# A hybrid decoder layer on 8 cores: two recurrence blocks ahead of the keys, constants in two transfers on SP's queue, fewer repeated bias rows, LayerNorm's rows spread by TensorE

## The chip, the cores and the metric

One Trainium2 chip, 8 cores, one launch. Each core runs the same program on its own 64 tokens and reads all that it needs from memory itself; nothing is exchanged. The metric is device time in microseconds of the slowest core, as the median of several runs.

## The reference

One layer over 512 tokens of width 2048, in float32:

```
q, k, v, g_attn, x_rnn, g_rnn, m_attn, m_rnn = split(x @ w_in)
attn  = softmax(q k^T / 8 + bias[t5_bucket(dist)], with a sink per head) v   # window 128, 16 heads, 4 kv heads
y_attn = (attn * silu(g_attn)) @ w_attn_out
c  = causal_depthwise_conv4(x_rnn) + conv_b
r, i = sigmoid(blockdiag(c, w_r) + b_r), sigmoid(blockdiag(c, w_i) + b_i)    # 16 blocks of 128 channels
log_a = -8 r softplus(-lam);  h[s] = exp(log_a) h[s-1] + sqrt(1 - exp(2 log_a)) i c
y_rnn = (h * silu(g_rnn)) @ w_rnn_out
out = (sigmoid(m_attn) y_attn + sigmoid(m_rnn) y_rnn) @ w_out
result = LayerNorm(2^0.25 x + out) * ln_g + ln_b
```

## The kernel before, in words

A core owns 64 tokens but needs `x_rnn` of all tokens up to its own, as the recurrence runs along the sequence. So it has a 512-token copy of `x`, transposed, as 16 k-tiles of 128 x 512 (`xt`), zero where the sequence has not begun.

**Precision.** Products over 512 tokens are made of float32 split in two parts (`hi`, a rounded copy that ScalarE writes, and `lo`, the rest, that VectorE writes): three matmuls for each k-tile (`recurrence_part`, L850 to L852; `recurrent_gates`, L897 to L899; `previous_keys`, L859 to L861). Products over the core's own 64 tokens are plain float32 (`own_unit`, L886; `own_keys`, L867): two matmuls on the two column halves of the array for each weight unit.

**Units.** All weights come as units of 128 x 1024 float32 (512 KB): 8 of x (two k-tiles each), 8 of k/v weights (`kv`), 2 for each of the 16 recurrence blocks (`wx`), 208 own units (q, gates, mixers, the two branch projections, the output projection). The list `STREAM` is the order in which SyncE (SP) issues them into a ring of 16 slots `raw` (L342); a slot is used again when its unit has been split or multiplied. When the last recurrence block has read `xt`, its place serves as 16 more slots, `raw_more`. `ITEMS` is TensorE's order.

**Steps.** `STEPS` is a table written by hand that every engine walks in program order. Steps `("A", u)`, u = 0 to 7: as x unit u lands, recurrence block 0 takes its two k-tiles (6 matmuls), then keys and values of that unit (6 matmuls over the 128 tokens before, L859 to L861, and 2 pairs for the own tokens, L867). Then for block t = 1 to 15 four steps: `(t, 0)` first half of block t (24 matmuls) and the gates of block t - 1, `(t, 1)` a batch of own units, `(t, 2)` second half, `(t, 3)` another batch (5 or 6 units, `BATCH`). Softmax and the attention products sit in steps (3, 1) to (5, 3). Steps `("T", i)`, i = 0 to 7: the rest. T0 has one unit, the gates of block 15 and the residual (L876); T1 the last units that need not wait for `h_own` of block 15; T2 and T3 those that do; T4 to T7 the output projection, with the transposes of `mixed` (L904).

**Recurrence of a block**, off TensorE: ScalarE and VectorE make the convolution (L416, L578) and split it, TensorE the gates, ScalarE sigmoids, exp, tanh and root (L435 to L452, each with a table load), VectorE the scan (L609) and `h_own` (L613, L616).

**Other transfers** are issued by GpSimd (POOL), L354 to L376: at the start the bias table, the one-hot rows, the identity (`ident`), the channel constants (`chan_sb`), sinks, `valid_sb` and `keep_sb`, the last four partly as one row read again for each partition; after step (A, 5) the bias rows of 16 heads, each written 64 times to memory (1024 KB, L365) and read back slanted (L368); after the attention LayerNorm's scale and shift, each row read again for 64 partitions (`ln_gb`, 4 times 256 KB, L375).

**Warm-up.** TensorE begins with `WARM_UP` = 5 float32 matmuls of 64 x 64 by 256 columns on zeros (L953).

## Time and profile before

| | us |
|---|---|
| median of 3 runs (lowest to highest) | 455.81 (455.12 to 456.51) |
| the profiled execution: its own time | 455.61 |
| its span, slowest core (core 6) | 453.8 |
| spans of the 8 cores | 449.2 to 453.8 |
| TensorE busy, share of the span | 433.7, 96% |
| memory traffic of a core | 140.46 MB, mean 309 GB/s |

A busy TensorE is not one at its peak. The sum of the prediction is made against the profiled execution, whose time is its span and 1.8 us around it; it lies 0.2 us under the median.

### The profile page before, as it was taken

To read this page: it belongs to the slowest core of one execution; us is meant where nothing else is said; L and a number is where in the kernel's file an instruction comes from. 1 tells how busy PE (TensorE), PEld (TensorE's weight loads), DVE (VectorE), ACT (ScalarE), POOL (GpSimd) and SP (SyncE) were. 2 spreads that over 40 slices of the span, in tenths; PEclk is the share of its full clock that TensorE was granted. 3 is DMA by queue.
4 is the path that set the end of the run, shared out by engine and by line. 5 is a ranking of instruction groups with operands and counts; after the bars stand their busy time and mean duration, and the time that the engine had idled before them with its cause. 6 is when DMAs were issued, how large, how long until landed. Compare 5 with 4: busy or idle time off the path is not lost.

```text
span 453.8 us, 5020 instructions; the slowest of 8 cores (449.2 to 453.8 us)
## 1 busy us (share of the span) xinstructions
PE 433.7 (96%) x1916; PEld 241.5 (53%) x1916; DVE 194.8 (43%) x300; ACT 210.8 (46%) x276; POOL 8.9 (2%) x19
## 2 busy tenths in 40 slices
PE   6599999999999999999999999999999999988993
PEld 3356655555555666565556555655565556542321
DVE  3486545453546244353535343525252525343003
ACT  3465445454755443545354645554545554670000
POOL 4000100000000001000000000000000000000000
PEclk9999999999999999999999999999999999998998
DMA  7999999999999999999999999999998989999991
GB/s 194 264 350 322 283 291 343 335 340 318 324 338 338 318 311 296 322 341 326 332 327 320 313 314 299 331 288 332 320 311 296 322 253 336 335 343 339 303 346 63
DMA packets 40887, 140.46 MB, mean 309 GB/s; under 512 B 4725, under 2 KB 6949, under 8 KB 40864
## 3 DMA queue, kind: packets, MB, share of 16 engines
q1 hardware_dynamic: 39744, 136.86, 91.6%
q0 software_dynamic: 1120, 3.29, 3.9%
q8 instruction: 15, 0.25, 0.2%
q14 instruction: 8, 0.07, 0.0%
HBM read 138.55 MB, written 1.57 MB: 309 GB/s over the span
## 4 chain that ended last, share of the span: by engine, by line
PE 78%; DMA 15%; DVE 2%; ACT 2%; SPq 1%; issue 1%; DVEq 0%
PE own_bank L886 30%; PE xr_bank L850 13%; PE xr_bank L851 12%; PE xr_bank L852 12%; DMA raw<-own_units 6%; PE misc L886 6%; DMA raw_more<-own_units 4%; DMA raw<-x_units 4%; PE gate_bank L897 2%; PE gate_bank L898 2%; PE gate_bank L899 2%; SPq L342 1%; PE misc L926 1%; DVE xt L561 1%; DVE kv_lo L566 1%
## 5 line engine op out<-in xcount | busy, mean ns | idle before, releaser
L886 PE MATMUL own_bank<-raw,x_own 128*64 128x512 f32 x512 | 115.4, 597 | 0.6 <-DMA raw<-own_units 0.6
L850 PE MATMUL xr_bank<-xt,wx_hi 128*128 128x512 f32 x256 | 105.1, 410 | 4.4 <-DVE xt L561 2.2
L851 PE MATMUL xr_bank<-xt,wx_hi 128*128 128x512 f32 x256 | 101.1, 395 | 0.0
L852 PE MATMUL xr_bank<-xt,wx_lo 128*128 128x512 f32 x256 | 100.9, 394 | 0.0
L850 PEld LDWEIGHTS xr_bank<-xt,wx_hi 128*128 128x128 f32 x256 | 48.3, 189 | 43.1 <-issue 29.0
L886 PEld LDWEIGHTS own_bank<-raw,x_own 128*64 128x64 f32 x512 | 34.5, 136 | 67.4 <-issue 65.8
L578 DVE SCALAR_TENSOR_TENSOR xc<-xr_bank,chan_sb,xc 128x511 f32<-128x511 f32 (+2 forms) x48 | 35.9, 748 | 57.0 <-ACT xc L416 55.9
L570 DVE TENSOR_TENSOR wx_lo<-raw,wx_hi 128x1024 fp32r<-128x1024 f32 x31 | 37.9, 1222 | 51.1 <-ACT wx_hi L408 51.0
L852 PEld LDWEIGHTS xr_bank<-xt,wx_lo 128*128 128x128 f32 x256 | 48.6, 190 | 10.9
L851 PEld LDWEIGHTS xr_bank<-xt,wx_hi 128*128 128x128 f32 x256 | 48.5, 190 | 8.8
L435 ACT ACTIVATE rec<-gate_bank,chan_sb 128x512 f32<-128x512 f32 x16 | 11.0, 688 | 87.9 <-PE gate_bank L899 87.9
L416 ACT ACTIVATE xc<-xr_bank,chan_sb 128x512 f32<-128x512 f32 x16 | 12.4, 776 | 73.5 <-PE xr_bank L852 67.7
L592 DVE TENSOR_TENSOR drive<-drive,xc 128x512 f32<-128x512 f32 x16 | 11.1, 692 | 75.5 <-ACT drive L436 75.5
L408 ACT ACTIVATE wx_hi<-raw 128x1024 fp32r<-128x1024 f32 x31 | 32.3, 1043 | 2.6 <-DMA raw<-wx_units 2.6
L886 PE MATMUL misc<-raw,h_own 128*64 128x512 f32 x120 | 28.9, 627 | 2.7 <-DVE h_own L616 2.7
L444 ACT ACT_TABLE_LOAD x16 | 20.5, 1283 | 1.5 <-DVE scales L646 1.3
L435 ACT ACT_TABLE_LOAD x16 | 20.5, 1283 | 0.3
L452 ACT ACT_TABLE_LOAD x16 | 20.5, 1283 | 0.3
L609 DVE TENSOR_TENSOR_SCAN norm<-rec,drive 128x512 f32<-128x512 f32 x16 | 19.6, 1225 | 1.7
L886 PEld LDWEIGHTS misc<-raw,h_own 128*64 128x64 f32 x120 | 8.4, 141 | 19.3 <-issue 15.8
L886 PE MATMUL own_bank<-raw,mixed_t 128*64 128x512 f32 x64 | 14.8, 597 | 0.7 <-DMA raw<-own_units 0.7
L886 PE MATMUL own_bank<-raw_more,mixed_t 128*64 128x512 f32 x64 | 14.7, 596 | 0.3 <-DMA raw_more<-own_units 0.3
(148 smaller groups left out, 377.1 us busy)
## 6 DMA issues: line engine op xcount, KB each, us to landing
raw<-own_units SPq DMA_DIRECT2D x190, 512.0 KB, 12.7
raw<-wx_units SPq DMA_DIRECT2D x31, 512.0 KB, 14.2
raw_more<-own_units SPq DMA_DIRECT2D x18, 512.0 KB, 17.5
raw<-kv_units SPq DMA_DIRECT2D x8, 512.0 KB, 17.9
raw<-x_units SPq DMA_DIRECT2D x7, 512.0 KB, 18.8
gate_raw<-gate_units SPq DMA_DIRECT2D x16, 128.0 KB, 15.7
bias_rows<-g_rnn POOLq DMA_DIRECT2D x1, 1024.0 KB, 13.9
ln_gb<-ln POOLq DMA_DIRECT2D x4, 256.0 KB, 10.6
```

The source lines that it names most:

```text
L408: A(wx_hi[:, h, :], raw_of(("wx", t, h)), ACT.Copy).then_inc(wx_hi_ready, 1)
L416: A(xc[:, t % 2, :], xr_bank[:, t % 2, :], ACT.Identity, scale=chan_sb[:, t, 3:4], bias=chan_sb[:, t, 4:5]).then_inc(conv_begun, 1)
L435: A(rec[:, t % NR, :], gate_bank[:, 0, :], ACT.Sigmoid, bias=chan_sb[:, t, 5:6]).then_inc(sig_r_ready, 1)
L444: A(decay_sq[:, :], rec[:, t % NR, :], ACT.Exp, scale=scales[:, 2, t:t + 1]).then_inc(decay_sq_ready, 1)
L452: A(norm[:, :], norm[:, :], ACT.Sqrt).then_inc(norm_ready, 1)
L570: V.tensor_tensor(wx_lo[:, h, :], raw_of(("wx", t, h)), wx_hi[:, h, :], ALU.subtract).then_inc(wx_lo_ready, 1)
L578: V.scalar_tensor_tensor(xc[:, t % 2, back:S], xr_bank[:, t % 2, 0:S - back], chan_sb[:, t, 3 - back:4 - back], xc[:, t % 2, back:S], ALU. ...
L609: V.tensor_tensor_scan(norm[:, :], rec[:, t % NR, :], drive[:, t % NR, :], 0.0, ALU.mult, ALU.add).then_inc(scan_done, 1)
L850: mm(bank, hi, xt[:, k, 0, :], start=(k == 0), stop=False)
L851: mm(bank, hi, xt[:, k, 1, :], start=False, stop=False)
L852: return mm(bank, lo, xt[:, k, 0, :], start=False, stop=(k == KT - 1))
L886: ins = mm(bank[rows], tokens[:, k, :], weights[:, CHUNK * n:CHUNK * n + CHUNK], start=(k == 0 and kind != "out"), stop=(k == last))
```

## The change

- **Order.** A's steps now hold no keys: each x unit serves blocks 0 and 1 (12 matmuls). Eight steps `("K", j)` follow, each with one kv unit; after every odd one come 3 own units of q (`AMONG_KEYS`). Blocks 2 to 15 keep their four steps. Block 1's split weights lie for this time where `kv_hi` and `kv_lo` lie (`split_of`). Convolution, gates and splitting of blocks 0 and 1 are spread over K's steps; sigmoids, exp and scan of block 0 stand in step (2, 0).
- **Constants.** POOL issues none at the start. They come in two transfers on SP's queue, `lasting_sb` (128 x 520 values, ahead of x unit 6) and `passing_sb` (128 x 216, ahead of kv unit 1, with the one-hot rows); rows that were repeated by the transfer now lie repeated in memory.
- **Bias rows.** Written 19 times instead of 64 (304 KB instead of 1024 KB), read back by 8 transfers of 16 partitions instead of 2 of 64. The mask is added in step (3, 1) instead of (2, 1).
- **Warm-up.** 9 matmuls instead of 5.
- **LayerNorm.** POOL loads the 4 rows of scale and shift and a choice matrix (20 KB) when block 15 is done; in T0 TensorE spreads them with 4 matmuls of 4 rows (`share_norm_rows`), and ScalarE copies them to `ln_gb`.
- **The last blocks.** 16 instead of 14 `rn` units stand ahead of block 15's steps, so 2 instead of 3 in step (15, 1) and 3 instead of 4 in T1.

```diff
-BEFORE += [(("rn", p), k) for p in range(2) for k in range(EARLY)]
-HELD = [(("rn", p), k) for p in range(2) for k in range(EARLY, KT - 2)]
-TAIL = {0: HELD[8:9], 1: HELD[9:-1], 2: [(("rn", 0), KT - 2), (("rn", 0), KT - 1)], 3: [HELD[-1], (("rn", 1), KT - 2)],
+BEFORE += [(("rn", p), k) for p in range(2) for k in range(HK)]
+HELD = [(("rn", p), k) for p in range(2) for k in range(HK, KT - 2)]
+TAIL = {0: HELD[7:8], 1: HELD[8:-1], 2: [(("rn", 0), KT - 2), (("rn", 0), KT - 1)], 3: [HELD[-1], (("rn", 1), KT - 2)],
...
+AMONG_KEYS = 3
+BATCHES = [("K", j) for j in range(1, XU, 2)] + [(t, j) for t in range(2, KT - 1) for j in (1, 3)]
+BATCH = {b: [BEFORE.pop(0) for _ in range(AMONG_KEYS)] for b in BATCHES[:XU // 2]}
...
+STEPS = [(c, u) for c in "AK" for u in range(XU)] + [(t, j) for t in range(2, KT) for j in range(4)] + [("T", i) for i in range(len(TAIL))]
...
-        WARM_UP = 5
+        WARM_UP = 9
...
+                if item == ("x", 6, 0):
+                    sp_eng.dma_start(lasting_sb[:, :], lasting).then_inc(lasting_landed, 16)
+                if item == ("kv", 1, 0):
+                    sp_eng.dma_start(passing_sb[:, :], passing).then_inc(passing_landed, 16)
+                    sp_eng.dma_start(one_hot_sb, one_hot).then_inc(passing_landed, 16)
...
+            pool.wait_ge(rows_copied, 1)
+            pool.dma_start(bias_rows_d, bias_rows.unsqueeze(1).broadcast_to([HEADS, REPEATS, SPAN])).then_inc(rows_stored, 16)
...
+            pool.wait_ge(items_done, DONE["rec", KT - 1, 1])
+            pool.dma_start(ln_rows, ln[:, 0:UNIT]).then_inc(last_landed, 16)
+            pool.dma_start(row_choice[:, :, :], ln[:, UNIT:].rearrange("p (n m) -> p n m", n=2)).then_inc(last_landed, 16)
...
+                    if c == 2:
+                        gate_sigmoids(0)
+                        decays(0)
+                        norm_root(0)
...
+                    for n in range(2):
+                        for p in range(2):
+                            act.wait_ge(norm_shared, 2 * n + p + 1)
+                            A(ln_gb[:, n, p, :], (xr_bank, gate_bank)[n][:, p, :], ACT.Copy).then_inc(norm_kept, 1)
...
+            def share_norm_rows():
+
+                pe.wait_ge(last_landed, 32)
+                pe.wait_ge(conv_tap, 3 * KT)
+                for n in range(2):
+                    if n == 1:
+                        pe.wait_ge(sig_i_ready, KT)
+                    for p in range(2):
+                        mm((xr_bank, gate_bank)[n][:, p, :], row_choice[:, n, :], ln_rows[:, p * CHUNK:p * CHUNK + CHUNK], start=True, stop=True
+                           ).then_inc(norm_shared, 1)
...
                     for k in range(UK * j, UK * j + UK):
-                        if k in (0, HK):
-                            pe.wait_ge(wx_lo_ready, 1 if k == 0 else wx_number(0, 1))
-                        elif k == UK:
-                            pe.wait_ge(wx_lo_ready, 2)
                         pe.wait_ge(x_lo_ready, x_number(k))
-                        recurrence_part(0, k)
+                        for t in range(2):
+                            if k in (0, UK, HK):
+                                pe.wait_ge(wx_lo_ready, t + (1 if k == 0 else 3 if k == UK else 5))
+                            ins = recurrence_part(t, k)
+                    ins.then_inc(items_done, 1)
+                    continue
```

The order on TensorE in the first steps, before: one x unit (6 matmuls of block 0), then its kv unit, then the next x unit.

```order
L953 MATMUL gate_bank<-g_rnn_t 64x256 x4
L850 MATMUL xr_bank<-xt,wx_hi 128x512 [waits x_lo_ready,wx_lo_ready]
...
L852 MATMUL xr_bank<-xt,wx_lo 128x512
L859 MATMUL misc<-kv_hi,xt 128x512 [waits kv_lo_ready]
...
L861 MATMUL misc<-kv_lo,xt 128x512
L867 MATMUL own_bank<-raw,x_own 64x512 x2
L850 MATMUL xr_bank<-xt,wx_hi 128x512 [waits x_lo_ready,wx_lo_ready]
```

And now (`kv_hi` and `kv_lo` hold block 1's weights here):

```order
L1018 MATMUL gate_bank<-g_rnn_t 64x256 x8
L904 MATMUL xr_bank<-xt,wx_hi 128x512 [waits wx_lo_ready,x_lo_ready]
...
L906 MATMUL xr_bank<-xt,wx_lo 128x512
L904 MATMUL xr_bank<-xt,kv_hi 128x512 [waits wx_lo_ready]
...
L906 MATMUL xr_bank<-xt,kv_lo 128x512
L904 MATMUL xr_bank<-xt,wx_hi 128x512 [waits x_lo_ready]
```

Nothing but x stands between one x unit's matmuls and the next one's; the keys have moved behind all eight.

TensorE in T0 and T1 now, after the gates of block 15 (before, the residual's last row is followed at once by units of `misc<-raw,h_own`, 5 of them ahead of the one that needs `h_own` of block 15):

```order
L930 MATMUL own_bank<-lasting_sb,x_own 64x128 x7
L951 MATMUL xr_bank<-z,row_choice 128x512 [waits conv_tap,last_landed]
L951 MATMUL xr_bank<-z,row_choice 128x512
L951 MATMUL gate_bank<-z,row_choice 128x512 [waits sig_i_ready]
L951 MATMUL gate_bank<-z,row_choice 128x512
L940 MATMUL misc<-raw,h_own 64x512 [waits raw_landed9,own_kept]
```

Four matmuls have come in, with a wait for a POOL transfer ahead of them, and 4 units stand behind them ahead of the one that needs block 15.

## Rows read from the trace of the kernel before

**Rows 1.** Page, parts 1, 2 and 5: busy time, 40 slices of 11.3 us, two groups.
```profile
PE 433.7 (96%) x1916; PEld 241.5 (53%) x1916; DVE 194.8 (43%) x300; ACT 210.8 (46%) x276; POOL 8.9 (2%) x19
...
GB/s 194 264 350 322 283 291 343 335 340 318 324 338 338 318 311 296 322 341 326 332 327 320 313 314 299 331 288 332 320 311 296 322 253 336 335 343 339 303 346 63
...
L570 DVE TENSOR_TENSOR wx_lo<-raw,wx_hi 128x1024 fp32r<-128x1024 f32 x31 | 37.9, 1222 | 51.1 <-ACT wx_hi L408 51.0
...
L435 ACT ACT_TABLE_LOAD x16 | 20.5, 1283 | 0.3
```
**Rows 2.** Windows: us, busy PE, PEld, DVE, ACT, POOL (count); granted clock, DMA share, GB/s.
```profile
60.00:376.00 316.00, 315.39 (x1422) 182.35 (x1420) 137.53 (x200) 162.54 (x218) 2.07 (x4) 1.00 0.98 319
...
376.00:400.00 24.00, 24.00 (x105) 13.62 (x102) 11.29 (x19) 12.58 (x16) 0.00 (x0) 1.00 1.00 330
400.00:425.00 25.00, 22.32 (x120) 8.62 (x121) 7.17 (x12) 7.60 (x10) 0.00 (x0) 0.93 1.01 338
```
**Rows 3.** Timeline of TensorE, first 30 us: start, length, instruction, idle before and releaser.
```profile
1.99 4.53 PE L953 MATMUL gate_bank<-g_rnn_t 64*64 64x256 f32 x10 [1.99 <-DVE g_rnn_t L721]
8.71 0.80 PE L850 MATMUL xr_bank<-xt,wx_hi 128*128 128x512 f32 x1 [2.19 <-DVE wx_lo L555]
...
14.09 0.80 PE L859 MATMUL misc<-kv_hi,xt 128*128 128x512 f32 x1 [2.45 <-DVE kv_lo L566]
...
20.43 0.49 PE L850 MATMUL xr_bank<-xt,wx_hi 128*128 128x512 f32 x1 [2.24 <-DVE xt L561]
...
23.71 0.60 PE L861 MATMUL misc<-kv_lo,xt 128*128 128x512 f32 x1
24.14 0.41 PE L859 MATMUL misc<-kv_hi,xt 128*128 128x512 f32 x1
...
25.95 0.50 PE L850 MATMUL xr_bank<-xt,wx_hi 128*128 128x512 f32 x1
...
28.91 1.08 PE L867 MATMUL own_bank<-raw,x_own 128*64 128x512 f32 x4
29.92 0.50 PE L850 MATMUL xr_bank<-xt,wx_hi 128*128 128x512 f32 x1
```
**Rows 4.** Timeline of ScalarE, first 20 us.
```profile
11.72 1.06 ACT L400 ACTIVATE kv_hi<-raw 128x1024 fp32r<-128x1024 f32 x1 [1.40 <-DMA raw<-kv_units]
17.84 1.06 ACT L393 ACTIVATE xt<-raw 128x1024 fp32r<-128x1024 f32 x1 [5.06 <-DMA raw<-x_units]
```
**Rows 5.** DMA, 0 to 20 us, slices of 0.5 us; POOL's queue: packets, MB, engines' share.
```profile
GB/s 0 0 0 0 119 283 51 4 49 117 49 211 298 314 374 417 425 407 391 359 316 152 95 38 66 174 103 156 235 149 244 310 271 287 312 328 344 363 324 328
...
q0 software_dynamic: 304, 0.41, 17.4%
```
**Rows 6.** DMA issues: KB of each, median us from issue to landing.
```profile
bias_rows<-g_rnn POOLq DMA_DIRECT2D x1, 1024.0 KB, 13.9
...
valid_sb<-key_valid POOLq DMA_DIRECT2D x1, 96.0 KB, 10.1
...
table_sb<-table POOLq DMA_DIRECT2D x1, 2.0 KB, 5.7
```
**Rows 7.** The chain that ended last, 394 to 454 us: start, length, what.
```profile
394.01 5.30 PE misc L886 x24
...
401.54 0.68 ACT drive L436
...
409.51 0.24 DVE h_own L616
...
425.33 19.74 DMA raw_more<-own_units
445.07 0.14 issue
```
**Rows 8.** Spans and clocks of two cores.
```profile
core 1: 453.0 us, clock 0.993
...
core 6: 453.8 us, clock 0.989
```
**Rows 9.** Core 1's timeline of TensorE, start of x unit 2.
```profile
24.79 0.50 PE L850 MATMUL xr_bank<-xt,wx_hi 128*128 128x512 f32 x1
```
**Rows 10.** Core 6, TensorE's only wait between 26 and 400 us.
```profile
62.37 1.08 PE L886 MATMUL own_bank<-raw,x_own 128*64 128x512 f32 x4 [0.61 <-DMA raw<-own_units]
```
**Rows 11.** VectorE, 82 to 108 us: the mask, and the first scores with bias.
```profile
83.50 1.75 DVE L758 TENSOR_TENSOR probs<-probs,valid_sb 128x1536 f32<-128x1536 f32 x1
...
106.34 0.95 DVE L652 SCALAR_TENSOR_TENSOR probs<-misc,probs 128x768 f32<-128x768 f32 x1
```
**Rows 12.** TensorE's timeline in T0 to T2.
```profile
402.65 4.46 PE L886 MATMUL misc<-raw,h_own 128*64 128x512 f32 x20
409.79 2.80 PE L886 MATMUL misc<-raw,h_own 128*64 128x512 f32 x6 [2.68 <-DVE h_own L616]
```
**Rows 13.** Window while the bias rows are stored.
```profile
46.00:52.00 6.00, 6.00 (x25) 3.80 (x24) 0.75 (x1) 1.57 (x3) 0.84 (x2) 1.00 0.99 260
```

More of the change, by code:

```diff
@@ L64 @@
     if c == "A":
-        if j == 0:
-            STREAM += [("x", 0, 0), ("wx", 0, 0), ("kv", 0, 0)]
-        else:
-            STREAM += [("x", j, 0), ("kv", j, 0)]
-        if j == XU // 2 - 2:
-            STREAM.append(("wx", 0, 1))
-        if j == XU - 1:
-            STREAM.append(("wx", 1, 0))
-        ITEMS.append(("first", j, 0))
+        STREAM.append(("x", j, 0))
+        if j in (0, XU // 2 - 1):
+            STREAM += [("wx", t, int(j > 0)) for t in range(2)]
+        ITEMS.append(("first", j, 0))
+    elif c == "K":
+        STREAM.append(("kv", j, 0))
+        if j == XU // 2:
+            STREAM.append(("wx", 2, 0))
+        ITEMS.append(("keys", j, 0))
+        if step in BATCHES:
+            STREAM += [("own", g, k) for g, k in BATCH[step]]
+            ITEMS += [("own", g, k) for g, k in BATCH[step]]
     elif c == "T":
@@ L143, in bank_turn, with hybrid_layer @@
     return n % 2, n // 2
-def hybrid_layer(nc, x_units, kv_units, wx_units, own_units, gate_units, chan, constants, one_hot,
-                 table, sinks, key_valid, keep, ln, out):
+def hybrid_layer(nc, x_units, kv_units, wx_units, own_units, gate_units, lasting, passing, one_hot,
+                 ln, out):
     with ExitStack() as ctx:
@@ L318, in slot_free @@
                 elif kind == "kv":
-                    sp_eng.wait_ge(items_done, DONE["first", a, 0])
+                    sp_eng.wait_ge(items_done, DONE["keys", a, 0])
                 else:
@@ L353, in _ @@
         def _(pool):
-            pool.dma_start(table_sb[0:BUCKETS, :], table).then_inc(table_landed, 16)
-            pool.dma_start(one_hot_sb, one_hot).then_inc(table_landed, 16)
-            pool.dma_start(ident[:, :, :], constants).then_inc(ident_landed, 16)
-            pool.dma_start(chan_sb[:, :, :], chan).then_inc(chan_landed, 16)
-            for half in range(2):
-                rows = slice(OWN * half, OWN * half + OWN)
-                pool.dma_start(neg_sinks[rows, :], sinks[half].partition_broadcast(OWN)).then_inc(small_landed, 16)
@@ L984, in _ @@
                     continue
[L986 removed]
+                if step == (2, 1):
                     turn_keys()
```

242 lines of the change are left out of this document (141 added, 101 removed).

## The prediction

> **What bounds the kernel now.** I read the page first: TensorE is busy 96% of the span, VectorE and ScalarE under half, and the memory traffic stands at 280 to 350 GB/s from the third slice on [rows 1]. Two resources are nearly full, so the question for each stage is which one waits. The windows answer it: from 60 to 376 us TensorE is busy 315.39 of 316 us at the full granted clock while the DMA engines move 319 GB/s; from 376 on, when TensorE's own-unit stages need more bytes per microsecond, they move 330 and 338 [rows 2]. So the middle belongs to TensorE, with a small reserve in the memory.
>
> At the end the chain of waits shows the other side: the last own unit is issued at 425.33 and lands at 445.07, and TensorE's last 4 matmul records hang on it [rows 7]. There the transfers set the end. But they are issued into slots that TensorE frees, so if TensorE comes earlier by some time through the whole middle, the queue of the tail fills earlier by the same time. What is saved ahead of 376 us moves the end; what is saved on TensorE behind it, hardly.
>
> The start is where time lies idle. TensorE's timeline shows four bursts with holes of 2.19, 2.45 and 2.24 us, and matmuls of 512 columns 0.43 us apart (1.2 GHz) until 24.14; from there the step falls to about half (2.4 GHz), after 3.7 us of unbroken work since 20.43 [rows 3]. One x unit with its keys takes 29.92 - 25.95 = 3.97 us at that pace. At 25.95 two had been done, so 25.95 - 7.94 = **18.0 us** had gone on core 6 without useful work at full pace.
>
> Why the last hole: ScalarE sat 5.06 us until x unit 1 landed, at 17.8, while kv unit 0 ahead of it had landed at 11.7 [rows 4]. The DMA rates say more: 300 to 425 GB/s from 6 to 10.5 us, then 38 to 235 for 4.5 us, then 244 and more again [rows 5]. In this stretch POOL's transfers are under way: they make up 0.41 MB of the 20 us but hold the engines 17.4% of them, and their 96 KB of repeated `valid_sb` rows take 10.1 us to land [rows 5, 6].
>
> **The change, part by part.** The profiled execution took 455.6 us for a span of 453.8; its 1.8 us outside I keep.
>
> *Start.* Nine warm-up matmuls at 4.53 / 5 = 0.91 us end at 1.99 + 8.15 = 10.1 [rows 3]; x unit 0's first pieces were ready at 8.71 and now need one piece more, so the warm-up decides. Then come 12 matmuls for x unit 0 instead of 6. At 0.43 us they take 5.1 us; if the clock rises after 3.7 us as before, 4.5. They end between 14.6 and 15.3, I take 14.9. When is x unit 1 ready? Its place in the queue is the fourth 512 KB, 2.10 MB. The rates sum to 2.09 MB at 10.5 us [rows 5], so it can't land before 10.5. Kv unit 0, the third, had its 1.57 MB at 9.0 and landed at 11.7, 2.7 us later; with the same lag x unit 1 lands at 13.2. Midway is 11.9, and 2.6 us for the splitting (17.8 to 20.43) give 14.5, ahead of 14.9. So TensorE does not wait. Twelve matmuls at full pace are (3.97 - 1.01) / 12 x 12 = 3.0 us [rows 3], 1.01 being the own pair from 28.91 to 29.92; so the loss is 14.9 - 3.0 = **11.9 us**; with landing at 13.2 it is 15.8 - 3.0 = 12.8, with a high clock from the first matmul x unit 1's 14.5 decides and it is 11.5. From then on an x unit gives 3.0 us of TensorE work per 512 KB, which take 1.6 us at 330 GB/s, so ScalarE (1.06 us a unit [rows 4]) and VectorE (1.22 [rows 1]) keep ahead too, also with the two wx units between.
>
> The slowest core need not be the same. Without its loss core 6 is 453.8 - 18.0 = 435.8; core 1 is 453.0 - (24.79 - 7.94) = 436.1 [rows 8, 9]. So the new span is 436.1 + 11.9 = 448.0, against 453.8: **-5.8**. The bounds are -6.2 and -4.9.
>
> The clock: the old warm-up of 4.53 us was followed by matmuls 0.43 apart, so 64 x 64 tiles on zeros did not raise it [rows 3], and I count the four more as delay, not as gain. The Trainium skill, TensorE: Matmul & The Clock Gate, section "Why this matters for your kernels", advises to warm up with matmuls before the work that counts; by it the matmuls from 10.1 on would run at the high level, which is the 11.5 above, 0.4 us less.
>
> *Constants on SP's queue.* 395 KB become 401 KB behind x unit 5; at 330 GB/s that is 1.3 us in a stage where the memory is ahead of TensorE: 0. The Trainium skill, DMA: Bandwidth & Descriptors, section "Rules for kernel authors", says that spreading transfers over SP, ACT and GpSimd does not help bandwidth because all run on the same 16 engines; it speaks against any gain from the queue itself, and the second rival prices it.
>
> *Keys' stage.* The matmuls are those of before. New waits: `kv_lo` of unit 1 needs 1.06 + 1.22 us after the last x matmul, kv unit 0 gives 2.5 us of cover: 0 to 0.3. In step (2, 0) ScalarE now has block 0's sigmoids, exp and root, three table loads of 1.28 [rows 1] and six functions of about 0.7, some 8 us, ahead of block 1's; following the order through (2, 2), the copy of q is ready about 0.4 us after TensorE asks for it in (2, 3). I take **+0.7**, between 0 and 2.
>
> *Bias rows.* 0.74 MB less to write, and TensorE's one wait in the middle, 0.61 us [rows 10], falls away: **-0.6**. The mask, 1.75 us, now stands ahead of the first scores in VectorE's order at step (3, 1) [rows 11]; the second scores wait for it behind 5.3 us of own units, so it is covered; without that cover it would cost 1.75.
>
> *LayerNorm.* Four matmuls of 512 columns: the warm-up's row gives 0.91 us for 256 columns at 1.2 GHz, the same cycles, so 3.6 us together (1.8 if they were like one tile of an own unit pair). They stand in T0, where before TensorE did 4.46 us of own units and then waited 2.68 for `h_own` of block 15 [rows 12]. Now 3.6 + 4 units of 5.30 / 6 = 0.88 (24 records, 4 a unit [rows 7]) = 7.1 us stand against the same 7.14: the hole is filled, 0. The clock falls after that hole (granted 0.93 in the window [rows 2]); without the hole up to 1.7 us of slow matmuls go, but the tail's transfers cover that: 0. ScalarE's four copies come after block 15's root and before the transposes. The 1.03 MB less from POOL lie in the middle, where no one waited.
>
> Sum: 436.1 + 11.9 + 0.7 - 0.6 = 448.1, that is -5.7, and 455.6 - 5.7 = 449.9; with the 0.2 us by which the median lies higher, **450.1 us**.
>
> **Rivals.**
> 1. *The memory becomes the bound in the keys' stage.* TensorE would end K at about 11.9 + 23.7 + 32.7 = 68.3 us, and 34 units, constants, the store and its read, 19.6 MB, must have come. At 319 GB/s after 10.5 us 20.5 MB have; at the 283 to 291 of the fifth and sixth slices [rows 1] only 18.6, and 1.0 MB is 3.1 us: 453.2. Against it: those slices held the store of 1 MB, with 260 GB/s [rows 13]. Signs: TensorE waits for `raw<-own_units` from 50 to 100 us.
> 2. *POOL's small rows cost only their bytes.* Then x unit 1 lands 0.39 MB / 0.33 = 1.2 us earlier than 17.8 and TensorE starts it at 19.2 with 3.0 us of work done and 3.7 us at half pace again: 19.2 - 3.0 + 1.9 = 18.1 lost, as before; 455.9. Against it: the rate's hole is far larger than 0.4 MB.
> 3. *The LayerNorm rows land late.* POOL issues at 394.0 on the old scale; TensorE asks at 402.65, 8.6 us later [rows 7, 12]. POOL's transfers took 5.7 (2 KB) to 13.9 us [rows 6]; at 13.9 plus 0.7 for the second issue all units behind wait 6.0 us, of which the tail's transfers hide about 3: 453.1. For 2 KB the nearest row is 5.7, no wait.
> 4. *Slower: the x units come no earlier and nothing fills the wait.* Keys were what TensorE did between x units. If the slow stretch comes from the memory's start itself, x unit 1 lands at 17.8 plus 0.9 for two more issues ahead, TensorE starts it at 21.3 and again at half pace: 21.3 - 3.0 + 1.9 = 20.2, +2.2 on core 6, 457.9. It decides from a landing after 18.2 on. Against it: POOL's share of the engines just then.
>
> **How the numbers follow.** Forecast 0.69; rivals 0.12, 0.07, 0.08, 0.04. A measurement of this kernel can tell about 0.3% from no change. Faster by more: forecast, rivals 1 and 3, 0.89. Within: rival 2, 0.07. Slower: rival 4, 0.04. The range goes from 447.3 (all bounds of the start low, waits 0, and the cores closer together) to 453.9, which takes in rivals 1 and 3; outside lie rivals 2 and 4 and some 0.06 of the low side.
>
> **What would show it.** Right: TensorE without a hole over 1 us from 10.1 us on, x unit 1 landed before 14 us, rates without the dip after 10.5; the first K matmuls near 36 us; T0's four matmuls without a DMA wait and less than 1 us ahead of the unit that needs block 15; the last matmuls still paced by transfers. Wrong: a wait for x unit 1 after 16 us, DMA waits between 50 and 100 us, a wait of several us at `last_landed`, or a TensorE that is early at 390 and an end that is not, which would mean that the tail's transfers do not move with it.

## The result and the profile after

The changed kernel takes 454.22 us (median of 10 runs), the kernel before on the same chip 456.30 (10 runs): ratio **0.9941**, 95% interval 0.9917 to 0.9964. It is faster by 0.4 to 0.8%, some 2 to 3 us where 5.7 were forecast, and 454.22 lies just above the forecast's range. Medians here and below are of all executions, while ratios leave out those in a slower state that any of these kernels can show, of which the changed kernel had two in ten (476.93 and 476.21); the other eight have a median of 453.58, just inside the range of 447.3 to 453.9.

The page of the profiled execution (453.08 us), parts 1, 3 and 4: busy time, which answers to [rows 1], the queues, and the chain that ended last:

```profile
span 451.3 us, 5056 instructions; the slowest of 8 cores (446.9 to 451.3 us)
PE 439.0 (97%) x1932; PEld 244.3 (54%) x1932; DVE 195.1 (43%) x300; ACT 213.1 (47%) x281; POOL 6.2 (1%) x15
...
q1 hardware_dynamic: 40220, 137.27, 93.2%
q0 software_dynamic: 544, 1.12, 1.0%
...
PE 88%; DMA 5%; ACT 3%; DVE 2%; issue 1%; DVEq 0%; ACTq 0%
```

POOL's queue fell from 3.9 to 1.0% of the engines' time, TensorE is one point busier. Now the start, TensorE's timeline on core 4, which with core 0 is the slowest:

```profile
1.99 7.94 PE L1018 MATMUL gate_bank<-g_rnn_t 64*64 64x256 f32 x18 [1.99 <-DVE g_rnn_t L766]
9.86 0.79 PE L904 MATMUL xr_bank<-xt,wx_hi 128*128 128x512 f32 x1
...
13.86 0.50 PE L904 MATMUL xr_bank<-xt,kv_hi 128*128 128x512 f32 x1
14.21 0.39 PE L905 MATMUL xr_bank<-xt,kv_hi 128*128 128x512 f32 x1
14.43 0.39 PE L906 MATMUL xr_bank<-xt,kv_lo 128*128 128x512 f32 x1
14.66 0.40 PE L904 MATMUL xr_bank<-xt,wx_hi 128*128 128x512 f32 x1
```

No hole is left where [rows 3] had three of over 2 us; x unit 1 begins at 14.66 with nothing waited for (forecast 14.9; 14.2 to 15.2 on the eight cores). Over the eight cores TensorE's idle time from the warm-up's first matmul to 40 us fell from 6.1 to 0.2 us (means of their timelines), and the first real matmul moved from 8.5 to 9.9. The start did what was forecast. Then, on core 4, TensorE's timeline at three places behind it:

```profile
87.65 0.66 PE L969 MATMUL misc<-lasting_sb,g_rnn 128*128 128x128 f32 x4 [2.30 <-DVE g_rnn L854]
88.23 4.49 PE L940 MATMUL own_bank<-raw,x_own 128*64 128x512 f32 x12
...
270.18 1.08 PE L940 MATMUL own_bank<-raw,attn_t 128*64 128x512 f32 x4
272.09 3.65 PE L940 MATMUL own_bank<-raw,attn_t 128*64 128x512 f32 x16 [0.83 <-ACT sig_ma L491]
...
401.79 1.98 PE L951 MATMUL xr_bank<-z,row_choice 4*128 4x512 f32 x4
403.61 1.88 PE L951 MATMUL gate_bank<-z,row_choice 4*128 4x512 f32 x4
405.41 7.93 PE L940 MATMUL misc<-raw,h_own 128*64 128x512 f32 x28
```

First, the transposes of q in step (2, 3) wait 2.30 us (0.4 to 2.3 by core, mean 1.5), and 12 matmul records behind them take 4.49 us where others take 2.7: the granted clock is at half, 1.2 GHz, for 3.4 us. In this profile it fell there on core 4 alone; cores 0 and 6 waited 2.3 us too and kept it. Over the profiles of all runs, 15 of the 30 cores that waited 2.2 to 2.4 us at this place had the fall, so such a wait may bring it and need not. Second, 0.83 us on every core ahead of the second unit of at 1. Third, the LayerNorm matmuls take 3.6 us and fill the hole as forecast, but 7 own units behind them take 7.93 us, 1.13 each instead of 0.88, though TensorE was never idle there. Windows of core 4 tell where that is (columns as in [rows 2]):

```profile
400.00:404.00 4.00, 4.00 (x37) 2.65 (x38) 0.69 (x1) 3.97 (x6) 0.00 (x0) 1.00 1.01 367
404.00:412.00 8.00, 8.00 (x28) 2.52 (x28) 3.25 (x6) 4.38 (x7) 0.00 (x0) 0.79 1.02 333
412.00:425.00 13.00, 13.00 (x66) 4.47 (x64) 2.44 (x4) 1.20 (x2) 0.00 (x0) 1.00 0.97 326
```

On core 4 the granted clock is whole while the four matmuls run and 0.79 in the window behind them. It fell on all eight cores, to half for 3.4 us on six of them and for 6.8 us on cores 0 and 5; on cores 0, 5 and 6 it fell while the four matmuls were still running.

Why q is late is seen on ScalarE's timeline of core 4, with the chain's own piece for the same unit above it:

```profile
44.94 24.07 DMA raw<-wx_units
```

```profile
69.03 1.06 ACT L433 ACTIVATE wx_hi<-raw 128x1024 fp32r<-128x1024 f32 x1 [2.96 <-DMA raw<-wx_units]
70.11 1.28 ACT L460 ACT_TABLE_LOAD   x1
...
82.40 0.71 ACT L472 ACTIVATE norm<-rec,scales 128x512 f32<-128x512 f32 x1
83.01 0.71 ACT L473 ACTIVATE rec<-rec,scales 128x512 f32<-128x512 f32 x1
83.62 1.04 ACT L433 ACTIVATE wx_hi<-raw 128x1024 fp32r<-128x1024 f32 x1
```

The second wx unit of block 2, issued at 44.94, lands 24 us later, and ScalarE waits 2.96 us for it (1.0 to 3.3 on the eight cores) with both blocks' sigmoids and decays queued behind. From 70.11 to 84.7 it has no idle time. VectorE waits for the end of that row (3.52 us at L615, which splits the next wx unit), and its copy of q stands behind. TensorE needs that copy before it can turn q.

### The profile page after: what moved, and what is told of

Its sections match the earlier page's. It is cut to its first block, busy times and chain, and to the rows that moved or that the text cites. A ratio compares the mean times of both kernels' runs of the same rounds, so it can differ in the third digit from the quotient of the medians.

```text
span 451.3 us, 5056 instructions; the slowest of 8 cores (446.9 to 451.3 us)
## 1 busy us (share of the span) xinstructions
PE 439.0 (97%) x1932; PEld 244.3 (54%) x1932; DVE 195.1 (43%) x300; ACT 213.1 (47%) x281; POOL 6.2 (1%) x15
## 4 chain that ended last, share of the span: by engine, by line
PE 88%; DMA 5%; ACT 3%; DVE 2%; issue 1%; DVEq 0%; ACTq 0%
PE own_bank L940 31%; PE xr_bank L904 14%; PE xr_bank L905 12%; PE xr_bank L906 12%; PE misc L940 7%; DMA raw<-wx_units 5%; PE gate_bank L1018 2%; PE gate_bank L962 1%; PE gate_bank L963 1%; PE gate_bank L964 1%; PE misc L991 1%; ACT L469 1%; ACT L460 1%; PE gate_bank L951 0%; PE own_bank L921 0%
## 5 line engine op out<-in xcount | busy, mean ns | idle before, releaser
L904 PE MATMUL xr_bank<-xt,wx_hi 128*128 128x512 f32 x240 | 97.6, 406 | 0.0
L905 PE MATMUL xr_bank<-xt,wx_hi 128*128 128x512 f32 x240 | 94.4, 393 | 0.0
L906 PE MATMUL xr_bank<-xt,wx_lo 128*128 128x512 f32 x240 | 94.1, 392 | 0.0
L904 PEld LDWEIGHTS xr_bank<-xt,wx_hi 128*128 128x128 f32 x240 | 45.2, 188 | 31.3 <-issue 22.1
L615 DVE TENSOR_TENSOR wx_lo<-raw,wx_hi 128x1024 fp32r<-128x1024 f32 x29 | 35.4, 1222 | 49.6 <-ACT wx_hi L433 49.6
L623 DVE SCALAR_TENSOR_TENSOR xc<-xr_bank,lasting_sb,xc 128x511 f32<-128x511 f32 (+2 forms) x48 | 35.9, 748 | 47.6 <-ACT xc L441 46.5
L906 PEld LDWEIGHTS xr_bank<-xt,wx_lo 128*128 128x128 f32 x240 | 45.3, 189 | 10.1
L460 ACT ACTIVATE rec<-gate_bank,lasting_sb 128x512 f32<-128x512 f32 x16 | 11.0, 687 | 83.0 <-PE gate_bank L964 82.9
L905 PEld LDWEIGHTS xr_bank<-xt,wx_hi 128*128 128x128 f32 x240 | 45.4, 189 | 8.5
L441 ACT ACTIVATE xc<-xr_bank,lasting_sb 128x512 f32<-128x512 f32 x16 | 12.4, 774 | 61.0 <-PE xr_bank L906 61.0
L940 PE MATMUL misc<-raw,h_own 128*64 128x512 f32 x128 | 31.9, 648 | 0.0
L654 DVE TENSOR_TENSOR_SCAN norm<-rec,drive 128x512 f32<-128x512 f32 x16 | 19.6, 1225 | 1.6
L425 ACT ACTIVATE kv_hi<-raw 128x1024 fp32r<-128x1024 f32 x8 | 8.5, 1061 | 18.6 <-DMA raw<-kv_units 9.1
L940 PE MATMUL own_bank<-raw,attn_t 128*64 128x512 f32 x64 | 14.8, 598 | 0.8 <-ACT sig_ma L491 0.8
## 6 DMA issues: line engine op xcount, KB each, us to landing
raw_more<-own_units SPq DMA_DIRECT2D x16, 512.0 KB, 14.2
raw<-kv_units SPq DMA_DIRECT2D x8, 512.0 KB, 17.3
```

Of the source, the lines that this page charges most:

```text
L441: A(xc[:, t % 2, :], xr_bank[:, t % 2, :], ACT.Identity, scale=chan_sb[:, t, 3:4], bias=chan_sb[:, t, 4:5]).then_inc(conv_begun, 1)
L460: A(rec[:, t % NR, :], gate_bank[:, 0, :], ACT.Sigmoid, bias=chan_sb[:, t, 5:6]).then_inc(sig_r_ready, 1)
L615: V.tensor_tensor(lo[:, h, :], raw_of(("wx", t, h)), hi[:, h, :], ALU.subtract).then_inc(wx_lo_ready, 1)
L623: V.scalar_tensor_tensor(xc[:, t % 2, back:S], xr_bank[:, t % 2, 0:S - back], chan_sb[:, t, 3 - back:4 - back], xc[:, t % 2, back:S], ALU. ...
L654: V.tensor_tensor_scan(norm[:, :], rec[:, t % NR, :], drive[:, t % NR, :], 0.0, ALU.mult, ALU.add).then_inc(scan_done, 1)
L904: mm(bank, hi, xt[:, k, 0, :], start=(k == 0), stop=False)
```

## The experiments

All times are medians. Each stands beside the kernel before on its own chip, and the chips differ (459.8 us on the first, 456.8 to 457.2 on the others), so ratios are compared, or medians of one chip. "Idle" and "lost to the clock" are sums from TensorE's timelines and the granted clock, as means of the eight cores.

**The changed kernel once more** (`after_again`), on the chip of seven of the others.

> The changed kernel once more, unedited, as the one that the others of this chip stand against. Expected of its trace, as in its first one: wait ahead of the q matmuls in step (2, 3) 0.4 to 2.3 us by core, 0.83 us at about 272 us on all cores, the granted clock at half level for over 3 us behind the LayerNorm matmuls on most cores. Ratio to the kernel before 0.985 to 0.995.

454.31 us, ratio 0.9935 (0.9912 to 0.9958). Idle 1.7 us from 40 to 100 us, 0.83 at 272, 1.9 lost to the clock from 376 to 440. The half level around the LayerNorm matmuls came on seven of the eight cores here, not on core 0.

**q turned later** (`q_turn_late`).

```diff
-                if step == (ATT - 1, 3):
-                    pe.wait_ge(*read_of(("q", 0)))
-                    turn_blocks(misc[:, 0, :], q_tok).then_inc(q_turned, 1)
...
                 for g, k in (TAIL[j] if c == "T" else BATCH[step]):
...
+                if step == (ATT - 1, 3):
+                    pe.wait_ge(*read_of(("q", 0)))
+                    turn_blocks(misc[:, 0, :], q_tok).then_inc(q_turned, 1)
```

> The changed kernel with one edit: TensorE turns q in step (2, 3) behind that step's 6 own units instead of ahead of them. My theory (a late copy of q costs the wait and then the clock): the wait ahead of the 4 turning matmuls, 0.4 to 2.3 us by core, is gone because 5.3 us of own units cover it, and on the cores where it exceeded 1 us the 24 own records behind it take 5.3 instead of 7.1 us. The slowest core ends 2 to 4 us earlier: 450 to 452 us, ratio to the kernel before 0.986 to 0.990. Rival (the reserve is given back in the tail): the holes go but the last units' transfers then hold TensorE up, waits for raw reappear behind 425 us and the time stays within 0.7 us of the changed kernel's, ratio 0.993 to 0.995.

452.26 us, ratio 0.9831 (0.9799 to 0.9863), better than expected; of the same chip `ln_full` and `at_later`, which keep the wait, have 454.88 and 454.95, and all four executions of `q_turn_late` (451.82 to 452.62) lie below all of theirs (453.11 and up). The wait and the fall behind it are gone on all cores, and on some of them waits of 0.15 to 1.1 us for the last units are back. So both theories hold a part: the wait was paid, and the tail's transfers stand some 2 us behind.

**ScalarE's order** (`act_order`).

```diff
-                    wx_high(c, 1)
                     if c == 2:
                         gate_sigmoids(0)
                         decays(0)
+                    wx_high(c, 1)
+                    if c == 2:
                         norm_root(0)
```

> The changed kernel with one edit on ScalarE: in step (2, 0) block 0's two sigmoids and three decays stand ahead of the splitting of the second wx unit of block 2 instead of behind it. In the changed kernel ScalarE waits 1.3 to 4.2 us for that unit's transfer with those functions queued behind it. Theory A (TensorE, early from the start, has caught up with the transfers of the keys' stage, and ScalarE's order hands the lateness of one unit on to q): the wait for g_rnn in (2, 3) falls by ScalarE's wait, to 0 to 0.5 us on every core, and no half-level clock follows there; the slowest core ends 2 to 4 us earlier, ratio to the kernel before 0.985 to 0.989. Theory B (it is the sum of ScalarE's functions and table loads, not the transfer ahead of them): the wait stays within 0.5 us of what it was, ratio 0.993 to 0.995. With theory A TensorE may now wait for the second wx unit itself, 0 to 1 us in (2, 2).

451.60 us, ratio 0.9912 (0.9877 to 0.9946), where 0.985 to 0.989 was expected. The interval takes in the 0.9935 of the changed kernel, so a gain in time is not shown. The trace is clear: ScalarE waits nowhere for that wx unit, and TensorE's wait for q is the same 0.42 us on all eight cores, with the clock whole behind it. Core 4:

```profile
85.97 0.66 PE L970 MATMUL misc<-lasting_sb,g_rnn 128*128 128x128 f32 x4 [0.42 <-DVE g_rnn L855]
86.56 5.37 PE L941 MATMUL own_bank<-raw,x_own 128*64 128x512 f32 x24
```

0.42 is what the forecast had read out of the order (about 0.4). Theory A for the wait: what came on top of 0.42 was the late transfer, handed on by ScalarE's order.

**More bytes in the keys' stage** (`run64`).

```diff
-RUN = 16
+RUN = 64
```

> The changed kernel with the bias rows stored as before, 64 times each instead of 19, so that 0.74 MB more are written near 50 to 57 us. Theory A (in the keys' stage the transfers are only just ahead of TensorE, so bytes there come back as a wait): ScalarE's wait for the second wx unit of block 2 is over 3 us on all cores, the wait for g_rnn in (2, 3) is at its largest of 2.3 us on all of them with the clock's fall on most, TensorE waits another 0.5 to 2.5 us for raw between 57 and 80 us; mean idle time from 40 to 100 us 3.0 to 5.0 us instead of 1.6, 1.5 to 3 us slower than the changed kernel. Theory B (only the 0.6 us wait of the mask that the kernel before showed): 0 to 0.7 us slower.

The edit also brings back the old way of reading the rows, 2 transfers of 384 KB in place of 8 of 96 KB, with the same bytes. 456.55 us, ratio 1.0001 (0.9976 to 1.0026), that is 2.2 us more than the changed kernel on the same chip, and the whole gain is gone. Idle from 40 to 100 us is 3.5 us. Core 7, windows and TensorE's waits:

```profile
48.00:54.00 6.00, 6.00 (x26) 2.33 (x24) 3.68 (x16) 0.67 (x1) 0.54 (x1) 1.00 0.96 337
54.00:60.00 6.00, 6.00 (x27) 2.78 (x26) 2.16 (x3) 1.89 (x3) 0.00 (x0) 1.00 1.04 214
```

```profile
63.10 0.50 PE L913 MATMUL misc<-kv_hi,xt 128*128 128x512 f32 x1 [1.22 <-DVE kv_lo L610]
76.69 0.47 PE L962 MATMUL gate_bank<-xc_hi,gate_hi 128*128 128x512 f32 x1 [2.64 <-ACT drive L461]
```

While the rows are stored the rate is 214 GB/s (238 to 263 on the other cores, 316 to 334 on those of the changed kernel), and it comes back as waits for keys and sigmoids. Theory A in time; the clause on all cores failed, as five of the eight cores took their loss earlier and then had no wait for q.

**Constants on POOL at the start** (`pool_rows`, repeated rows; `pool_packed`, one piece for each partition).

```diff
-                if item == ("x", 6, 0):
-                    sp_eng.dma_start(lasting_sb[:, :], lasting).then_inc(lasting_landed, 16)
...
+            pool.dma_start(passing_sb[:, :], passing).then_inc(passing_landed, 16)
+            pool.dma_start(one_hot_sb, one_hot).then_inc(passing_landed, 16)
+            pool.dma_start(lasting_sb[:, :], lasting).then_inc(lasting_landed, 16)
             pool.wait_ge(rows_copied, 1)
```

In `pool_rows` the mask and the sinks are instead `partition_broadcast` of one row.

> The changed kernel with the constants back on POOL's queue at the start of the program, and in the old form: valid_sb and neg_sinks as one row repeated over the partitions, 128 rows of 0.75 KB and 2 x 64 of 32 bytes. My theory (it is POOL's repeated rows that take the rate away at 10 to 15 us): the x units behind the first land 3 to 5 us later, TensorE has a hole of 2 to 5 us in the A steps and 1 to 2 us of half-pace matmuls behind it, and the end is 3 to 6 us later than the changed kernel's, ratio 1.007 to 1.013 to it. Rival (the order of x and kv units alone did it, the rows cost only their 0.4 MB): the x units land 1.2 us later, no hole over 1 us, the end within 1 us of the changed kernel's.

> The changed kernel with the constants issued by POOL at the start, but in the new form, packed so that each partition has one piece of its own (0.4 MB in all). My theory (the form of the rows and not the queue takes the rate away): the 0.4 MB come ahead of the first x units, these land 1 to 1.5 us later, a hole of 0 to 1.5 us in the A steps, the end 0 to 1.5 us later than the changed kernel's. Rival (any transfer of POOL's beside SP's takes more than its bytes): q0 over 10% of the engines' time in the first 20 us and a hole of 2 us or more, the end 3 us or more later, as with the repeated rows.

455.45 us (ratio 0.9963, 0.9941 to 0.9986) and 454.30 (0.9930, 0.9901 to 0.9958), beside 454.31 of the changed kernel. Core 0's windows, repeated rows first, then packed:

```profile
8.00:10.00 2.00, 2.00 (x6) 0.82 (x4) 1.16 (x3) 1.05 (x2) 0.00 (x0) 1.00 1.19 333
10.00:12.00 2.00, 2.00 (x5) 1.61 (x6) 0.96 (x1) 0.43 (x1) 0.00 (x0) 1.00 0.86 146
```

```profile
8.00:10.00 2.00, 2.00 (x6) 0.82 (x4) 1.11 (x3) 0.63 (x1) 0.00 (x0) 1.00 0.97 355
10.00:12.00 2.00, 2.00 (x5) 1.61 (x6) 0.49 (x1) 1.10 (x2) 0.00 (x0) 1.00 1.08 369
```

The form of the rows matters, but not on every core: with repeated rows the rate falls so on cores 0, 2, 5 and 7 and stays over 250 GB/s in every us from 8 to 16 on the other four; with packed ones no core falls under 230. Idle and clock together cost 4.0 us before 40 us with repeated rows (4.7 on the four cores with the fall of the rate, 3.3 on the others), 2.4 with packed ones, 0.5 without either. But of those 3.5 us only 1.1 reach the end, of 1.9 none: in both kernels the wait for q is gone on nearly all cores (idle from 40 to 100 us under 0.1). My theory held for the rate on half of the cores and failed for the time.

**The kernel before, its repeated rows later** (`before_late_rows`).

```diff
+            pool.wait_ge(items_done, DONE["first", 2, 0])
             for half in range(2):
                 rows = slice(OWN * half, OWN * half + OWN)
                 pool.dma_start(neg_sinks[rows, :], sinks[half].partition_broadcast(OWN)).then_inc(small_landed, 16)
```

> The kernel before with one edit: POOL issues the repeated rows (neg_sinks, valid_sb, keep_sb) only after TensorE has done the third x unit, while the order of x and kv units stays. Theory 1 (the repeated rows alone made the hole): the rate in SP's queue from 8 to 14 us stays at 290 or more, TensorE's hole ahead of the second x unit falls from 2.2 us to under 0.5 and the half pace behind it goes; the idle time in the first 40 us falls from 6.1 us (mean of the cores) to 3 to 4, and the kernel is 2 to 3.5 us faster than before, ratio 0.992 to 0.996. Theory 2 (the order of units made it too, in equal part): the idle time falls by only 1 to 2 us and the ratio is 0.996 to 0.999.

458.52 us, ratio 1.0028 (1.0007 to 1.0050): slightly slower, which neither theory had. Core 2's windows, then core 4's wait:

```profile
10.00:12.00 2.00, 1.65 (x3) 0.84 (x3) 0.96 (x1) 0.81 (x2) 0.00 (x0) 1.00 1.01 354
12.00:14.00 2.00, 0.12 (x1) 0.12 (x1) 1.26 (x2) 1.62 (x2) 0.00 (x0) 1.00 0.99 334
32.00:34.00 2.00, 2.00 (x10) 1.32 (x10) 2.00 (x4) 0.48 (x1) 0.70 (x1) 1.00 0.96 157
```

```profile
63.81 1.87 PE L887 MATMUL own_bank<-raw,x_own 128*64 128x512 f32 x4 [4.40 <-DMA raw<-own_units]
```

The rate stays whole at 10 to 14 us and falls at 32, where the rows now are, on all eight cores. TensorE idles 1.7 us less before 40 us (the amount of theory 2: the order of the units made the holes too) and 3.8 more from 40 to 100, waiting for own units (up to 7.8 us on core 2). What TensorE gained at the start it lost again near 60 us. Part of that may be the moved rows themselves: by 60 us 16.5 MB had landed, against 16.9 in the kernel before.

**Shorter warm-up** (`warm5`).

```diff
-        WARM_UP = 9
+        WARM_UP = 5
```

> The changed kernel with 5 warm-up matmuls instead of 9. The first 9 end at 9.86 us on all cores; 5 end at about 8.0, and x unit 0's pieces are ready at about 8.7. Theory A (the warm-up is only delay): the first matmul of block 0 starts 1.0 to 1.3 us earlier, the clock rises to the full level at the same time after the first matmul as now or earlier by as much, but x unit 1 still lands at 11.5 to 12.5 us, so a hole of 0.5 to 1.5 us opens ahead of it: gain 0 to 0.5 us. Theory B (the nine keep the clock level from falling back): the half level lasts longer behind the start on most cores, and the time is 0.5 to 2 us longer.

455.11 us, ratio 0.9937 (0.9912 to 0.9962): no difference from the changed kernel's 0.9935. The first matmul of block 0 moved from 9.9 to 8.1 us and 0.5 to 1.9 us of waiting for x unit 1 opened. The clock rose 3.0 to 6.1 us behind that first matmul with five warm-up matmuls, 3.1 to 5.0 us behind it with nine. Theory A.

**LayerNorm matmuls, three ways.** `ln_between` puts one behind each of four own units; `ln_full` lets them contract over 128 rows, 124 of zeros; `ln_old` takes the kernel before's POOL rows instead.

```diff
+            nc.gpsimd.memset(z[:, :, :], 0.0).then_inc(last_zeroed, 1)
+            nc.gpsimd.memset(row_choice[:, :, :], 0.0).then_inc(last_zeroed, 1)
...
-    mm((xr_bank, gate_bank)[n][:, p, :], row_choice[:, n, :], ln_rows[:, p * CHUNK:p * CHUNK + CHUNK], start=True, stop=True
+    mm((xr_bank, gate_bank)[n][:, p, :], row_choice[:, n, :], z[:, p, :], start=True, stop=True
```

> The changed kernel with one edit: the four LayerNorm matmuls no longer stand together in T0 but one behind each of the first four own units of T1 and T2. Theory A (the clock falls because TensorE does nothing but 4-row matmuls for 3.6 us): the granted clock between 404 and 412 us is 0.95 or more, an own unit takes 0.88 us instead of 1.12, and the end comes 1 to 2 us earlier, 451.5 to 453, ratio 0.989 to 0.992. Theory B (the clock falls for another reason, such as the small gate and residual matmuls ahead): the window shows 0.7 to 0.8 again, at a shifted place, and the time is the changed kernel's, ratio 0.993 to 0.995. In both no wait for block 15's h_own comes back, as the same work stands ahead of it.

> The changed kernel with one edit: z and the choice rows are set to zero by POOL before the LayerNorm rows land in their first 4 rows, and the four matmuls contract over all 128 rows, 124 of them zeros. Theory A1 (it is the number of rows in use that lets the clock fall): granted clock 0.95 or more between 404 and 412 us and 0.88 us a unit behind them, end 1 to 2 us earlier, ratio 0.989 to 0.992. Theory A2 (zeros count as little as rows not used, or the fall has another reason): clock 0.7 to 0.8 as in the changed kernel and its time, ratio 0.993 to 0.995. POOL's two memsets add 1 to 3 us before its DMAs; the rows then land at most 3 us later than now, where TensorE had some 2 us to spare, so a wait of 0 to 1 us for them is possible.

> The changed kernel with LayerNorm's rows as before: POOL repeats them over the partitions by four transfers once attention is done, TensorE has no LayerNorm matmuls and ScalarE no copies of them. Theory A (the four matmuls fill a hole that is there anyway, and what they add is only the fall of the clock, which the hole brought too): the hole of 2.7 us ahead of block 15's h_own is back, with over 3 us of half-level clock behind it on most cores, and the time is the changed kernel's within 0.7 us, ratio 0.992 to 0.996 to the kernel before. Theory B (their 3.6 us lie on the path, since TensorE and not the transfers sets the end now): 1 to 2 us faster than the changed kernel, ratio 0.989 to 0.991. Slower by over 1 us would show that the 1 MB of repeated rows took room from the weights near 150 us.

`ln_between`: 460.73 us, ratio 0.9980 (0.9952 to 1.0008), the worst ratio of its chip, against both theories. Core 0:

```profile
405.75 1.97 PE L940 MATMUL misc<-raw,h_own 128*64 128x512 f32 x4
407.65 2.07 PE L952 MATMUL gate_bank<-z,row_choice 4*128 4x512 f32 x2
409.65 1.98 PE L940 MATMUL misc<-raw,h_own 128*64 128x512 f32 x4
411.56 2.07 PE L952 MATMUL gate_bank<-z,row_choice 4*128 4x512 f32 x2
413.56 5.39 PE L940 MATMUL misc<-raw,h_own 128*64 128x512 f32 x12
```

Everything from 405.8 to 419 runs at half pace. On four cores the half level lasted 10 to 14 us, on one 3.4, on three it did not come. `ln_full`: behind these matmuls the clock fell on none of the eight cores (behind q's wait it still did, on four), and the units have their 0.89 us. Core 0:

```profile
401.55 1.98 PE L955 MATMUL xr_bank<-z,row_choice 128*128 128x512 f32 x4
403.37 1.88 PE L955 MATMUL gate_bank<-z,row_choice 128*128 128x512 f32 x4
405.18 6.23 PE L944 MATMUL misc<-raw,h_own 128*64 128x512 f32 x28
```

454.88 us, ratio 0.9887 (0.9852 to 0.9921), on the chip where q's wait was at its largest on most cores. Theory A1: it is the number of rows that the matmuls contract over, 4 or 128, and rows of zeros count. `ln_old`: 453.75 us, ratio 0.9942 (0.9922 to 0.9961), theory A: its 3.5 us of hole, and on seven cores the half level behind it, cost what the four matmuls and theirs cost.

**at 1 fourth in its step** (`at_later`).

```diff
+for step in ((9, 3), (10, 1)):
+    after = BATCHES[BATCHES.index(step) + 1]
+    BATCH[step], BATCH[after] = BATCH[step][:-2], BATCH[step][-2:] + BATCH[after]
 BATCH[KT - 1, 1] = HELD[:2]
```

> The changed kernel with one edit: two own units are moved from step (9, 3) to (10, 1) and two from (10, 1) to (10, 3), so that the first unit of at 1, which needs the bank that the sigmoid of ma 1 reads, is the fourth in its step as in the kernel before. Theory: the wait of 0.83 us in front of it at about 272 us, seen on all cores, is gone, since 1.8 us more of own units stand ahead, and the end comes 0.8 us earlier: 453.4 us, ratio 0.992 to 0.993. Rival: the batch is 8 units in (10, 3), and the freed 0.8 us is lost again to a wait for raw there or in the tail: ratio 0.994.

454.95 us, ratio 0.9880 (0.9851 to 0.9909). The 0.83 us are gone on all cores. No wait in (10, 3) took their place, and for the last units there are only waits of 0.2 us or less, as in the changed kernel. Its time is not told apart from the other edits' on that chip.

**Together.** `two_edits` is q later and at 1 later; `three_edits` has the 128-row LayerNorm matmuls too (`three_again` is the same kernel beside `two_edits`); `four_edits` adds ScalarE's order.

> The changed kernel with three edits together: q turned behind the own units of step (2, 3), the LayerNorm matmuls contracting over 128 rows of which 124 are zeros, and the two times two own units moved so that at 1 comes fourth in its step. My theory (the three waits and clock falls are what the prediction missed, and they add up): no wait over 0.4 us between 77 and 430 us, no half-level clock between 20 and 435 us, gates of block 15 at 393 to 395 us on the slowest core, and 3 to 5 us less than the changed kernel, ratio to it 0.989 to 0.993 and to the kernel before 0.976 to 0.984. Rival (the tail's transfers cover part): waits for raw on all cores behind 425 us, and only 1.5 to 3 us less.

> The three edits together (q turned behind its step's own units, LayerNorm matmuls over 128 rows with zeros, at 1 fourth in its step) and ScalarE's order in step (2, 0) as in act_order. The three alone left 0.4 to 0.8 us of waits for block 0's sigmoid at about 73 us. Expected: these go too, 0.3 to 0.7 us less than the three edits, which were 0.9815 of the kernel before: ratio 0.979 to 0.981, TensorE idle under 0.3 us between 40 and 400 us on every core. Rival (the tail's transfers take it): waits for raw behind 425 us grow by the same time, ratio 0.981 to 0.983.

> The changed kernel with two of the three edits, q turned behind its step's own units and at 1 fourth in its step, and the four LayerNorm matmuls as they are, over 4 rows. Against the three edits (0.9815 of the kernel before) it prices the fall of the clock in a clean kernel. Theory A (the fall is paid in full, 1.7 us a core and 3.4 where it lasts twice as long, since TensorE sets the end): ratio 0.9845 to 0.988, half-level clock between 400 and 412 us on 4 or more cores. Theory B (the tail's transfers cover it, as the forecast had it): ratio within 0.001 of the three edits' and waits for raw behind 425 us on the cores without a fall only.

> The three edits once more, on this chip, as the one that two_edits stands against: 0.980 to 0.984 of the kernel before, half-level clock on no core between 20 and 435 us.

Three edits: **448.28 us** beside 454.31 of the changed kernel (ratio to before 0.9815, 0.9780 to 0.9850), 6.0 us less; again 448.37 (0.9827, 0.9805 to 0.9850). No half level between 20 us and the last units. It beats both kernels. Four: 448.36 (0.9811, 0.9788 to 0.9835), the same, though idle from 40 to 100 us fell from 0.47 to 0.02 us: the rival, as the last units' transfers hold it. Waits for these behind 425 us sum to 0.8 us (mean of the cores) with four edits, 0.3 to 0.5 in the two profiles with three. Core 2 of the three edits has four such waits at the end:

```profile
433.92 1.08 PE L947 MATMUL own_bank<-raw,mixed_t 128*64 128x512 f32 x4 [0.85 <-DMA raw<-own_units]
435.16 1.08 PE L947 MATMUL own_bank<-raw,mixed_t 128*64 128x512 f32 x4 [0.17 <-DMA raw<-own_units]
436.47 1.08 PE L947 MATMUL own_bank<-raw,mixed_t 128*64 128x512 f32 x4 [0.23 <-DMA raw<-own_units]
437.70 1.08 PE L947 MATMUL own_bank<-raw,mixed_t 128*64 128x512 f32 x4 [0.16 <-DMA raw<-own_units]
```

Two edits: 449.95 (0.9860, 0.9834 to 0.9885), 1.6 us above the 448.37 of `three_again`; the executions of these two do not overlap (449.58 and up, 449.47 and down). The clock's fall at the 4-row matmuls costs that, though it strikes only some cores in a run, 5 of 8 in the profiled one. Core 6, `two_edits` and then `three_again`:

```profile
398.00:412.00 14.00, 14.00 (x46) 4.31 (x46) 4.89 (x8) 5.76 (x10) 0.00 (x0) 0.76 1.00 333
```

```profile
398.00:412.00 14.00, 14.00 (x60) 4.63 (x58) 5.68 (x9) 6.51 (x11) 0.00 (x0) 1.00 1.00 332
```

The same 14 us, 46 matmuls against 60.

## Why the prediction was right and wrong

*Start: right.* x unit 1 starts at 14.66 (14.9 forecast), the loss is 14.66 - 3.0 = 11.7 us (11.9), no dip of the rate, no hole. More warm-up is delay and not gain, also right: 7.94 us of it did not raise the clock, and the steps halved only at 13.86, 4 us into the full-size matmuls. One reading behind it was off: the granted clock of core 6 before was whole already from 17.3 to 20.7 us and fell back at the third hole, so 24.14 was its second rise; no term of the sum hangs on that. The Trainium skill, TensorE: Matmul & The Clock Gate, section "Why this matters for your kernels", advises to warm up with matmuls first where matmuls are to be timed accurately; with these 64 x 64 tiles of zeros four more gave nothing here (`warm5`: the same ratio).

*Keys' stage: the step that failed first.* I had added only the order of ScalarE's functions, 0.4 us of wait for q and +0.7 in all, at most 2. On core 4 the wait is 2.30 us and the slow matmuls behind it cost 1.7, together 4.0. `act_order` leaves exactly the 0.42; the rest is a wx unit that lands late. I weighed the memory of this stage as rival 1, with waits of TensorE for own units as its sign. It was there, though that sign was not: ScalarE stood between. Its count did not catch it either: the 19.6 MB of 34 units and the rest had landed by 64.2 to 65.4 us, before the 68 us at which they were due, yet the 34th unit, the one ScalarE waited for, was whole only at 66.9 to 69.7. The forecast itself had used such a lag between bytes and a whole unit at the start (2.7 us); here, where it was 2 to 5 us, it was left out, and ScalarE wants the unit at 66 us, ahead of TensorE. `run64` shows that bytes of this stage come back as time.

*Constants at 0: not shown wrong, but not free either.* With them out of the middle (`pool_packed`) ScalarE's wait is gone on nearly all cores, and the start pays as much. Whether fewer bytes in the middle did it or a TensorE that comes 2 us later was not parted.

*Bias rows: the term was mis-sized.* -0.6 was the one wait of before [rows 10]; with TensorE earlier the rows left out are worth 2.2 us (`run64`).

*Missed altogether: 0.83 us at 272.* The moved batches bring at 1's first unit from fourth to second in its step, ahead of the sigmoid that frees its bank.

*LayerNorm: size right, clock wrong.* 3.6 us in the hole, no wait for POOL's rows, cost 0 (`ln_old` within 0.6 us). But the step that "without the hole up to 1.7 us of slow matmuls go" failed: the fall came back at the matmuls, without a hole, and takes 2.1 us from 376 to 440 where it took 1.3 before.

*The tail: the step that failed second.* That the transfers set the end, so that "the tail's transfers cover" a slow clock there at a cost of 0, was read from a kernel in which they did [rows 7]. Now the last matmuls wait for no transfer on seven of the eight cores, core 4 among them, and once q's wait is gone the fall costs 1.6 us (`two_edits` against `three_again`). With waits and fall gone the transfers hold the end again.

How far this closes the sum: 448.1 us was forecast for the span and 451.3 measured. On core 4 the start takes off 0.2, q's wait and clock are 4.0 instead of 0.7, and at 272 us there are 0.8 where nothing was counted: 448.1 - 0.2 + 3.3 + 0.8 = 452.0, which is 0.7 us above the measured span and leaves that much unexplained. Core 0, with the same span, has q's wait of 2.3 without the fall and the longer fall in the tail (6.8 us at half level) instead. `three_edits`, without these waits and falls, has a span of 446.4; 448.1 without the forecast's 0.7 is 447.4. That it is lower still fits bias rows worth more than 0.6, but no run shows their worth in that kernel.

Rivals 2 and 4 did not happen (x units came early), nor did 3 (POOL's rows were there).

## What to carry to other kernels

Time won at the start moves one engine towards all the others' queues: count the bytes due by each stage against those landed, add the lag until a unit is whole, and look for the first late transfer on every engine that has it in its order, not only on the one that sets the time. A wait is not its own length only; if the clock falls behind it, it may be nearly doubled (2.30 us of wait and 1.7 of slow matmuls here). Where a table of steps is shifted, follow each bank and each copy to its new distance from the one that frees it.
